# First loads and splits in parts, and the last two down blocks ordered by token half

**Profiler page.** One profiled execution on the slowest core, in us unless ns is written; L12 is line 12 of the kernel. 1 busy time (PEld: TensorE's weight loads), 2 busy tenths in 40 slices (PEclk: granted clock), 3 DMA queues, 4 the chain that ended last, 5 costly groups with the idle time before them and its releaser, 6 DMA issues.

```text
span 3334.9 us, 54057 instructions
## 1 busy us (share of the span) xinstructions
PE 3231.6 (97%) x21836; PEld 3000.1 (90%) x21836; DVE 2106.8 (63%) x3258; ACT 1525.1 (46%) x2132; POOL 30.7 (1%) x44
## 2 busy tenths in 40 slices
PE   7999998999999997999999999999999999999998
PEld 7999998999999997999889888888888888888886
DVE  3458977545545567455776688777666566666566
ACT  4454444444444445444444444454444444444444
POOL 0000000000000000000000000000000000000000
PEclk9999999999999998999999999999999999999999
DMA  9335534454555542533345566666667766666663
GB/s 281 139 127 177 183 133 156 179 188 176 188 177 186 204 177 100 178 114 127 114 163 179 167 207 206 212 211 212 227 227 255 280 245 241 239 245 240 245 222 133
DMA packets 108266, 638.88 MB, mean 192 GB/s; under 512 B 11616, under 2 KB 28160, under 8 KB 38960
## 3 DMA queue, kind: packets, MB, share of 16 engines
q1 hardware_dynamic: 100368, 591.44, 49.9%
q0 software_dynamic: 7472, 44.57, 3.8%
q10 hardware_dynamic: 240, 0.25, 0.0%
HBM read 597.42 MB, written 38.80 MB: 191 GB/s over the span
## 4 chain that ended last, share of the span: by engine, by line
PE 91%; DVE 5%; ACT 1%; DMA 1%; issue 1%; DVEq 0%; ACTq 0%; SPq 0%
PE bank L411 14%; PE bank L375 14%; PE bank L376 14%; PE bank L377 14%; PE bank L412 7%; PE bank L1060 7%; PE bank L1059 7%; PE bank L1058 7%; PE bank L1026 2%; DVE wlo L360 2%; PE bank L538 1%; DMA raw<-stream 1%; PE bank L535 1%; ACT whi L354 1%; DVE dacc L1128 1%
## 5 line engine op out<-in xcount | busy, mean ns | idle before, releaser
L360 DVE TENSOR_TENSOR wlo<-raw,whi 128x1024 fp32r<-128x1024 f32 x1056 | 1287.4, 1225 | 1118.2 <-ACT whi L354 1117.0
L354 ACT CAST whi<-raw 128x1024 fp32r<-128x1024 f32 x1056 | 1103.1, 1048 | 1206.2 <-PE bank L377 679.3
L375 PE MATMUL bank<-xboth,whi 128*128 128x256 f32 x2912 | 832.8, 286 | 19.3 <-DVE wlo L360 16.0
L376 PE MATMUL bank<-xboth,whi 128*128 128x256 f32 x2912 | 827.0, 284 | 0.0
L377 PE MATMUL bank<-xboth,wlo 128*128 128x256 f32 x2912 | 826.9, 284 | 0.0
L411 PE MATMUL bank<-xboth,whi 128*128 128x512 f32 x2048 | 727.0, 399 | 0.0
L375 PEld LDWEIGHTS bank<-xboth,whi 128*128 128x128 f32 x2912 | 562.2, 193 | 21.2 <-issue 16.3
L412 PE MATMUL bank<-xboth,wlo 128*128 128x256 f32 x2048 | 573.1, 280 | 0.0
L376 PEld LDWEIGHTS bank<-xboth,whi 128*128 128x128 f32 x2912 | 562.4, 193 | 0.3
L377 PEld LDWEIGHTS bank<-xboth,wlo 128*128 128x128 f32 x2912 | 562.0, 193 | 0.0
L411 PEld LDWEIGHTS bank<-xboth,whi 128*128 128x128 f32 x2048 | 384.6, 188 | 89.7
(11 more groups left out here) (403 smaller groups left out, 3583.0 us busy)
## 6 DMA issues: line engine op xcount, KB each, us to landing
raw<-stream SPq DMA_DIRECT2D x528, 1024.0 KB, 4.8
up_activations<-ust SPq DMA_DIRECT2D x128, 128.0 KB, 5.1
gate_matrix<-gstage POOLq DMA_DIRECT2D x8, 2048.0 KB, 14.5
gslice<-gate_matrix POOLq DMA_DIRECT2D x8, 2048.0 KB, 10.8
uin<-up_activations SPq DMA_DIRECT2D x32, 512.0 KB, 5.6
relative_band<-cband POOLq DMA_DIRECT2D x1, 3072.0 KB, 36.9
xraw<-xt SPq DMA_DIRECT2D x1, 2048.0 KB, 7.8
cbias<-relative_band POOLq DMA_DIRECT2D x1, 2048.0 KB, 20.1
```

The lines of the kernel that those rows point to most:

```text
L354: nc.scalar.copy(whi[b.half][:, k, :], raw[b.raw][:, k, :]).then_inc(hi_done, 1)
L360: nc.vector.tensor_tensor(wlo[b.half][:, k, :], raw[b.raw][:, k, :], whi[b.half][:, k, :].bitcast(f32), ALU.subtract).then_inc(lo_done, 1)
L375: nc.tensor.matmul(o, whi[b.half][:, k, :], rhi[:, r, :], start=i == 0, stop=False)
L376: nc.tensor.matmul(o, whi[b.half][:, k, :], rlo[:, r, :], start=False, stop=False)
```

**Starting point.**

| what | value |
|---|---|
| time, median of 3 runs (lowest to highest) | 3334.78 us (3332.74 to 3339.86) |
| the profiled execution's own time | 3336.6 us |
| its span | 3334.9 us |
| mean granted clock of TensorE | 0.987 |
| TensorE busy (matmul) | 3231.6 us, 97% |
| VectorE / ScalarE / GpSimd busy | 2106.8 us, 63% / 1525.1 us, 46% / 30.7 us, 1% |
| chain that ended last, by engine | PE 91%, DVE 5%, ACT 1%, DMA 1%, issue 1% |
| DMA | 638.88 MB, mean 192 GB/s |

**Task.**

```python
def first_block(x, w_in, ...):
    band_bias = relative_band_bias(rel_bias)
    h = jnp.einsum('bsd,de->bse', x, w_in[l])       # x (1, 256, 2048)
    ...

def peer(h, wq, k1, k2, u, v):
    ...
    act = jax.nn.gelu(jnp.einsum('thkd,td->thk', u[ib], tb), approximate=False)
    return jnp.einsum('thk,thkd->td', gb * act, v[ib])

def second_block(x, ...):
    ...
    x = x + peer(rmsnorm(x, ln2_w), peer_wq, peer_k1, peer_k2, peer_u, peer_v)
    return rmsnorm(x, lnf_w)

def rmsnorm(x, w):
    xf = x * lax.rsqrt(jnp.mean(x * x, axis=-1, keepdims=True) + EPS)
    return xf * w
```

**Modification.**

- x is loaded, cast and subtracted in four quarters, and the first weight block in two halves, alternately with them. TensorE's first product waits for each quarter of x's low part as it comes to it.
- TensorE runs 16 matmuls of `ones` with `ones` ahead of the first product. Their output bank is not read.
- The DMAs of `onehot_b`, `relb_sb` and `vec` are issued by ScalarE behind the casts of x. The small product for the relative bias stands behind the first block on TensorE, and its copy into `cband` behind the two `c_kv` blocks on VectorE.
- Down blocks 126 and 127 are both run for token half 0, then both for token half 1. The low part of the last activations is made earlier.
- The norm of half 0 is done while TensorE works on half 1. Its gain and root are multiplied in by GpSimd in two steps. In half 1 quarters 1 and 3 get their gain on VectorE ahead of the root, and the root on ScalarE; quarters 0 and 2 get both on VectorE.
- Eight semaphores of constants are merged into one counter (`constants`). The hunks that only exchange such a wait, and one of the same kind for `xlo_ready`, are left out below.

```diff
@@ -77,6 +77,14 @@
 def turn(step, name):
 
     return TAKING_PART.get(step, NORMS).index(name) + 1
+
+
+CONSTANTS = ["zeros", "band", "ones", "iota", "ident", "cq", "glu", "ain"]
+
+
+def constant(name):
+
+    return CONSTANTS.index(name) + 1
 
 
 class Block:
@@ -298,6 +306,8 @@
     aglo = [ar(f"aglo{i}", [128, T], 102 + i, f32r) for i in range(3)]
     lnfb = ar("lnfb", [128, D], 32)
     dump = ar("dump", [128, 2 * NT, 512], 0)
+    gained0 = ar("gained0", [128, D], 64)
+    gained = [ar(f"gained{i}", [128, 512], 48 + 2 * i) for i in range(2)]
     fstat = ar("fstat", [128, 32], 105)
 
     def bank(i):
@@ -647,8 +657,21 @@
 
         @block.sync
         def _(sp):
-            sp.dma_start(xraw[:, :, :].rearrange("p k n -> p (k n)"), xt).then_inc(sem("x_loaded"), 16)
-            for n in range(RAW):
+            def load_x(q):
+                sp.dma_start(xraw[:, 4 * q:4 * q + 4, :].rearrange("p k n -> p (k n)"), xt[:, 4 * T * q:4 * T * q + 4 * T]
+                             ).then_inc(sem(f"x_loaded{q}"), 16)
+
+            def load_first(h):
+                sp.dma_start(raw[0][:, 8 * h:8 * h + 8, :].rearrange("p k c -> p (k c)"),
+                             stream[0][:, 1024 * h:1024 * h + 1024]
+                             ).then_inc(raw_loaded[0] if h else sem("first_half"), 16)
+            load_x(0)
+            load_first(0)
+            load_x(1)
+            load_first(1)
+            load_x(2)
+            load_x(3)
+            for n in range(1, RAW):
                 load(sp, Block(n))
             with sp.Fori(1, UP // 4) as g:
                 for i in range(4):
@@ -675,27 +698,32 @@
                     store_up(m)
                 if 0 <= j < CHUNKS and j % 4 == 0:
                     load_up(j // 4)
-            for j in range(NT):
-                for q in range(4):
-                    sp.wait_ge(sem("out_ready"), 4 * j + q + 1)
-                    sp.dma_start(out[:, D * j + 512 * q:D * j + 512 * q + 512], x1tok[:, j, 512 * q:512 * q + 512]
-                                 ).then_inc(sem("out_stored"), 16)
+            def store_out(t, q, src):
+                sp.dma_start(out[:, D * t + 512 * q:D * t + 512 * q + 512], src).then_inc(sem("out_stored"), 16)
+            for q in range(4):
+                sp.wait_ge(sem("out_pool"), q + 1)
+                store_out(0, q, gained0[:, 512 * q:512 * q + 512])
+            for i in range(2):
+                sp.wait_ge(sem("out_act"), i + 1)
+                store_out(1, 2 * i + 1, gained[i][:, :])
+                sp.wait_ge(sem("out_dve"), i + 1)
+                store_out(1, 2 * i, x1tok[:, 1, 1024 * i:1024 * i + 512])
             sp.wait_ge(sem("out_stored"), 16 * 4 * NT)
 
         @block.gpsimd
         def _(pool):
-            nc.gpsimd.memset(ident[:, :], 0.0).then_inc(sem("pool_memset"), 1)
-            nc.gpsimd.memset(cband[:, :], NEG).then_inc(sem("band_cleared"), 1)
-            nc.gpsimd.memset(ones[:, :], 1.0).then_inc(sem("ones_ready"), 1)
+            nc.gpsimd.memset(ident[:, :], 0.0).then_inc(sem("constants"), 1)
+            nc.gpsimd.memset(cband[:, :], NEG).then_inc(sem("constants"), 1)
+            nc.gpsimd.memset(ones[:, :], 1.0).then_inc(sem("constants"), 1)
             nc.gpsimd.iota(iota[:, :], [[1, 128]], base=0, channel_multiplier=0,
-                           allow_small_or_imprecise_dtypes=True).then_inc(sem("iota_ready"), 1)
-            pool.wait_ge(sem("pool_memset"), 1)
+                           allow_small_or_imprecise_dtypes=True).then_inc(sem("constants"), 1)
+            pool.wait_ge(sem("constants"), constant("zeros"))
             nc.gpsimd.affine_select(out=ident[:, :], in_=ident[:, :], compare_op=ALU.not_equal, fill=1.0, base=0,
-                                    pattern=[[-1, 128]], channel_multiplier=1).then_inc(sem("ident_ready"), 1)
-            nc.gpsimd.memset(cq[:, :, :, :], 0.0).then_inc(sem("cq_cleared"), 1)
-
-            pool.wait_ge(sem("xlo_ready"), 1)
-            nc.gpsimd.memset(glu[:, :, 0:CONV_K - 1], 0.0).then_inc(sem("glu_padded"), 1)
+                                    pattern=[[-1, 128]], channel_multiplier=1).then_inc(sem("constants"), 1)
+            nc.gpsimd.memset(cq[:, :, :, :], 0.0).then_inc(sem("constants"), 1)
+
+            pool.wait_ge(sem("xlo_ready"), 4)
+            nc.gpsimd.memset(glu[:, :, 0:CONV_K - 1], 0.0).then_inc(sem("constants"), 1)
 
             pool.wait_ge(sem("band_ready"), 1)
             pool.dma_start(band_d, cband[:, :].rearrange("h (a m) -> h a m", a=1).to_broadcast([HEADS, 128, 384])
...
@@ -758,20 +786,37 @@
                     pool.wait_ge(sem("x1tok_out"), 8)
                     pool.dma_start(lnfb[:, :], lnf.partition_broadcast(128)).then_inc(sem("lnf_loaded"), 16)
 
+            pool.wait_ge(sem("lnf_loaded"), 16)
+            for q in range(4):
+                cols = slice(512 * q, 512 * q + 512)
+                pool.wait_ge(sem("fin_rows"), q + 1)
+                nc.gpsimd.tensor_tensor(gained0[:, cols], x1tok[:, 0, cols], lnfb[:, cols], ALU.mult
+                                        ).then_inc(sem("pool_gained"), 1)
+            pool.wait_ge(sem("fin_root"), 1)
+            for q in range(4):
+                pool.wait_ge(sem("pool_gained"), q + 1)
+                part = gained0[:, 512 * q:512 * q + 512]
+                nc.gpsimd.tensor_scalar(part, part, fstat[:, 7:8], None, ALU.mult).then_inc(sem("out_pool"), 1)
+
         @block.tensor
         def _(pe):
+            pe.wait_ge(sem("constants"), constant("ones"))
+            for _ in range(16):
+                nc.tensor.matmul(bank(6)[:, 0:128], ones[:, :], ones[:, :], start=True, stop=True)
+            product(pe, Block(0), xhi, xlo, ready=lambda k: pe.wait_ge(sem("xlo_ready"), k // 4 + 1))
             pe.wait_ge(sem("onehot_loaded"), 32)
             nc.tensor.matmul(bank(7)[0:16, 0:128], relb_sb[:, :], onehot_b[:, :], start=True,
                              stop=True).then_inc(sem("band_product"), 1)
-            pe.wait_ge(sem("xlo_ready"), 1)
+
             def by_x(b, i, g):
                 product(pe, b, xhi, xlo)
             pst = Steps(pe, sem("pe_steps"))
-            for name in ("c_kv", "c_q", "c_gate"):
+            by_x(Block(1), 0, 0)
+            for name in ("c_q", "c_gate"):
                 blocks(pe, pst, FIRST[name], COUNT[name], by_x)
 
             wait_evacuated(pe, "c_gate")
-            pe.wait_ge(sem("ident_ready"), 1)
+            pe.wait_ge(sem("constants"), constant("ident"))
             for j in range(NT):
                 ins = nc.tensor.transpose(bank(4 + 3 * j)[:, 0:128], ckv[:, 1, 128 * j:128 * j + 128], ident[:, :])
             ins.then_inc(sem("cv_turned"), 1)
...
@@ -1038,16 +1083,14 @@
                 for g in groups_at(n - 2):
                     gate_group(g)
 
-            def token_rows(j, order):
+            def token_rows(j, order, ends):
 
                 b = Block(DOWN + j)
                 v_hi, v_lo = (x[b.half][:, :, :].rearrange("p k c -> p (k c)") for x in (whi, wlo))
                 a_hi, a_lo = aghi[j % 3], aglo[j % 3]
                 pe.wait_ge(sem("ag_lo"), j + 1)
-                pe.wait_ge(lo_done, 2 * b.count() + 1)
-                for i, (q, t) in enumerate(order):
-                    if i == 4 or j == CHUNKS - 1:
-                        pe.wait_ge(lo_done, 2 * b.count() + 2)
+                for q, t in order:
+                    pe.wait_ge(lo_done, 2 * b.count() + q // 2 + 1)
                     at_bank = DOWN_BANK[q, t]
                     if j == 0:
                         if at_bank >= 4:
@@ -1058,36 +1101,43 @@
                     nc.tensor.matmul(o[:, :], a_hi[:, tok], v_hi[:, col], start=j == 0, stop=False)
                     nc.tensor.matmul(o[:, :], a_lo[:, tok], v_hi[:, col], start=False, stop=False)
                     ins = nc.tensor.matmul(o[:, :], a_hi[:, tok], v_lo[:, col], start=False, stop=j == CHUNKS - 1)
-                    if j == CHUNKS - 1:
-                        ins.then_inc(sem("rows_done"), 1)
-                    elif i == 3:
-                        ins.then_inc(mm_half, 1)
-                    elif i == 7:
-                        ins.then_inc(mm_done, 1)
-
-            for j in range(CHUNKS - 1):
-                token_rows(j, [(q, t) for q in range(4) for t in range(NT)])
-            token_rows(CHUNKS - 1, [(q, t) for t in range(NT) for q in range(4)])
+                    if (q, t) in ends:
+                        ins.then_inc(ends[q, t], 1)
+
+            for j in range(CHUNKS - 2):
+                token_rows(j, [(q, t) for q in range(4) for t in range(NT)], {(1, 1): mm_half, (3, 1): mm_done})
+            for t in range(NT):
+                rows = [(q, t) for q in range(4)]
+                token_rows(CHUNKS - 2, rows, {})
+                token_rows(CHUNKS - 1, rows, {at: sem("rows_done") for at in rows})
 
         @block.vector
         def _(dve):
             st = Steps(dve, sem("dve_steps"))
```

(112 more changed lines are left out.)

**Forecast.** The bound was taken to be TensorE not having started and the norm after it stopped, with TensorE 97% busy between. Head 7 us (12.5 cut to 9, less 1 and 1) plus tail 6.2: together 13, giving 3321.5 us, likely 3314 to 3328.

**Effect.** Run time stayed within half a per cent, down by 0.31%.

The changed kernel takes 3323.5 us (median of 6 runs, 3319.67 to 3324.69) against 3333.76 us for the kernel before (median of 6 runs): ratio 0.9969, 95% interval 0.9957 to 0.9982. It is 10.3 us, 0.31%, faster, and the interval leaves out 1. The forecast was 3321.5 us in a range of 3314 to 3328.

A forecast was written before the change was run, and what follows sets the result against it.

The forecast's parts named there:

- the tail: After the last matmul: adds under TensorE and gains on two engines, less 1 us for extra products, save 6.2 us.
- the head: Start of the kernel up to the band copies: splitting x into quarters was to save 7 us after all deductions.
- The product starts near 8 us and block 0 (the first weight block) ends near 14: Start: first product near 8 in place of 18.09, first block's end near 14 in place of 26.5, 12.5 us gained.
- TensorE waits behind block 0 for the bias operands: After the first weight block: operands issued near 10.8 hold TensorE until about 17.5, cutting the 12.5 us to 9.
- the clock then falls to 0.50: After the gap behind the first weight block: a slower clock was forecast to cost 1 us.
- Take off 1 us, since the band copies run with TensorE further ahead: Under the band copies, where TensorE already idled 2.3 us in 40 to 60: a loss of 1 us.
- The gains are shared by two engines: 1.4 us less: Last norm's gains, 2.74 us before: sharing them between two engines was to save 1.4 us.
- The part up to the root: Second token half's adds: 3.9 us wait goes, three of four adds under TensorE (1.9 more), 1 us lost to extra products and late first half.
- The rival: Whole kernel: first-block gap and band copies eat the start's gain, a clock dip to 0.984 costs 10 us: 3339 us; no chance given.

**Why the prediction was right, and which of its terms were not.**

**The main cause.** The kernel got faster because TensorE's first product starts 8.5 us earlier (9.60 us in place of 18.09) and TensorE is then the limit nearly all the way, and because the last norm takes 3.3 us less after the last matmul (10.8 us in place of 14.1). In the two profiled executions the changed kernel is 7.8 to 8.0 us ahead from 300 to 1590 us. 7.9 and 3.3 make 11.2 us; the medians of six runs each differ by 10.3 us, ratio 0.9969 (0.9957 to 0.9982). With the changed tail and the old head the kernel was at 0.9986 (0.9976 to 0.9996), and its last matmul was followed by 10.8 us, so the tail's part is measured by itself; the head's part is what is left, and was not run alone. Its size is less sure than one pair of traces makes it look. Weight block 17 (the eighteenth) started at 121.80 and 120.30 us in the two kernels with the old head, and at 113.54 and 113.53 us in two with the new one, a gain of 6.8 to 8.3 us; and the kernel with only the tail changed was 3.9 us ahead of the kernel before at 1200 us, although its first loads and products are those of the kernel before. The forecast, 13 us, was right in direction and in its range, but that is in part luck, since large misses offset each other: the band copies came out 3.8 us better than forecast, the end of block 0 2.8 us worse and the last gains 2.7 us worse. In the profiled pair the head gave 7.9 us where 7 were forecast, and the tail 3.3 where 6.2 were.

**"The product starts near 8 us and block 0 (the first weight block) ends near 14": too early by 1.6 and 3.1 us.** So the lead at the end of block 0 was 9.7 us where 12.5 were forecast. The start waited for the first half of the weight block, which ScalarE had at 7.24 us. The warm-up ended at 7.56, TensorE was idle for 2.0 us, and the slow stretch came all the same: 16 matmuls in the first 3.40 us at a granted clock of 0.50 (1.2 GHz), then 34 in 3.90. In two other kernels with the same first loads and the same warm-up (one with the bias operands issued first, one with the last stores reordered) block 0 ran at full pace, 24 matmuls in 3.1 us, and ended no sooner (16.9 and 17.2 us; here 17.1), since TensorE then waited 0.9 and 1.3 us for the third quarter of x. With the 16 matmuls of ones taken out, the slow stretch was 2.8 us and block 0 ended at 17.1 as well, and from 140 to 540 us that kernel was 0.3 us ahead of the changed one. So block 0 ends no sooner than the quarters of x let it, with or without a warm-up, and the warm-up is worth nothing that the traces show. The slow stretch of the old head was 6.2 us in the kernel before, and 5.3 and 3.3 us in two other kernels with the same first loads, so its length differs between kernels that start alike; what sets it stays open.

**"TensorE waits behind block 0 for the bias operands": right, and later than forecast.** They were there at 19.07, not 17.5, since they were issued at 13.05; they took 6.0 us (before 6.7). The wait takes the lead from 9.7 us at the end of block 0 to 7.1 in block 1, and the clock then falls to 0.50 for 3.4 us, which takes another 1.5 (forecast: 1). With those two DMAs issued ahead of the casts of x, block 1 started at 17.66 us and block 2 came 3.2 us earlier. The low part of block 1 was then the limit, and the stretch at half clock did not come. That kernel's median was 3318.77 us, and its ratio (0.9942 to 0.9970) does not set it apart from the changed kernel.

**"Take off 1 us, since the band copies run with TensorE further ahead": the wrong sign.** The changed kernel gains 2.8 us there. Before, the copies that spread the relative bias began at 17 us, when TensorE was about to start block 0; a weight load then took up to 28 us, and TensorE stalled 1.2 us ahead of block 4 and 1.6 us ahead of block 5. Now they begin at 29.7 us, in block 2, and TensorE loses only 0.2 us, ahead of block 9. In the kernel before with nothing else changed, moving VectorE's copy that starts them behind the second block (so that they began at 34.3 us) removed both stalls and gave 2.8 us as well. In the kernel with only the tail changed the stalls were 1.6 us in all, so 2.8 is this pair's figure. The forecast took the stall for a price of being ahead; the runs show that it came from where the copies start. That they hurt there because the ring of loads was not yet running ahead is likely, and not shown by itself.

**"The gains are shared by two engines: 1.4 us less": it was 1.3 us more.** The part up to the root was sized well in sum: from the last matmul's end to the first gain 8.8 us became 4.2, a gain of 4.6 where 4.8 was forecast. It was not got as forecast: of the four adds of the second half, which were to lie under TensorE but for one, only the first 1.0 us did, because VectorE was busy with the root of the first half until 3308.9. From the first gain to the end 5.3 us became 6.6. The gains of VectorE did get shorter, 1.8 us in place of 2.7. But from their end to the end of the kernel it now takes 4.8 us, where it took 2.5. GpSimd takes 6.46 us to multiply the four quarters of the first token half by the root and ends at 3315.57, and until then the stores of the first half can't all leave: five of the eight quarters are stored at the very end, back to back at about 380 GB/s. SyncE issues them in order, at 0.49 us each, so that the last one, of a tile that was ready at 3315.90, is issued at 3317.43. With the stores ordered as they come ready, and two of them issued by ScalarE, the last issue came 1.3 us sooner but the end only 0.6 us, so the bytes and not the issues are the limit there. Of the two gains of VectorE the first took 1.14 us and the second 0.74, as all eight did before:

```profile
L1779 DVE SCALAR_TENSOR_TENSOR x1tok<-x1tok,fstat,lnfb x2: 741/942/1144, 3314.1 to 3315.2; 128x512 f32<-128x512 f32 x2
...
L1772 DVE TENSOR_TENSOR gained<-x1tok,lnfb x2: 681/681/681, 3311.3 to 3311.9; 128x512 f32<-128x512 f32 x2
```

The Trainium skill, "GPSIMD Engine Reference", section "1. Specifications", says that GpSimd's SBUF interfaces are shared with VectorE, with contention for instructions with two SBUF inputs. The trace agrees in part: the gain of 1.14 us began while GpSimd was multiplying, and a one-column product of 0.74 us, which takes 0.16 us elsewhere, ended as GpSimd's last product did. But the two products of line 1772, with the same two inputs, took 0.68 us each while GpSimd was busy too; no run separates the two engines.

**What was chance.** The two spans differ by 14.2 us, of which some 3.0 come at and shortly behind a stretch of 6.8 us near 1594 us with a granted clock of 0.50 in the kernel before, over the same work at 1.00 in the changed one. It was also there in the kernel without the warm-up and in none of the other four kernels that were tried, so it is not tied to the change.

**The rival, that the gap and the band copies eat the head's gain and one more dip of the clock costs 10 us (3339 us),** fell by the same marks: the gap and the clock took 4.1 us (9.7 to 5.6), the band copies gave 2.8 back, and the mean granted clock was 0.988, not 0.984.

**What to carry to other kernels.**

When the head of a kernel is split up to start TensorE sooner, look at what was issued first before and is now issued behind the casts: a 2 KB load that TensorE needs took 5 to 7 us to land wherever it was issued, and the gap cost a stretch at half clock as well. In this kernel a large side transfer (3 MB, 37 us) cost 1.6 to 2.8 us when it started with the first products, and 0 to 0.8 us when it started two blocks later. At the end, moving work under TensorE pays only as far as the bytes to be stored leave early too: count from the last matmul to the last root, and from there to the last byte, as two terms. And two traces of one kernel can be several microseconds apart in a mark, so compare a lead over several traces before it is put down to an edit.

**What was not expected of the hardware.**

- The gap of 2.0 to 2.3 us on TensorE behind block 0 was followed by about 3.4 us at half clock in all three kernels that had it, with the bias operands issued late (in the changed kernel at 19.80 us). A gap of 0.5 us in the same place, with the operands issued first, was not.
- The gap between the warm-up and block 0 was not so regular: 2.0 us was followed by 3.4 us at half clock in the changed kernel (at 9.56 us), while 2.5 and 1.7 us in two other kernels were not.
- The slow stretch at the first products was 3.4 us, or none at all, behind the same 16 float32 matmuls of 128 columns, about 6 us of work, and 2.8 us without them; and 3.3 to 6.2 us in three kernels with the same old first loads.
- Whole stretches at half clock come and go from one execution to the next over the same work: the one near 1594 us, with what follows it by 1700 us, is worth 3.0 us, nearly as much as the whole change of the tail.
